# First operands of four stages of a streaming encoder prepared in the stage ahead of each

**Profiler page.** The page is one execution under the profiler, slowest core; times in us unless marked ns, Lnnn a source line. Parts: engine busy times, 40 slices in busy tenths (PEclk is TensorE's granted clock), DMA queues, the critical chain, the costliest instruction groups (busy, mean ns, idle before and its releaser), DMA issues. The chain is left out here.

```text
span 2847.8 us, 36169 instructions
## 1 busy us (share of the span) xinstructions
PE 2657.1 (93%) x14103; PEld 2332.6 (82%) x14103; DVE 1429.0 (50%) x2275; ACT 987.0 (35%) x1816; POOL 91.0 (3%) x197
## 2 busy tenths in 40 slices
PE   7998796999899899799589999999989999999998
PEld 6887564888789877688489999999978888888887
DVE  5873462433311455366466666667744444544444
ACT  4331222332322344344256555556631112221211
POOL 0003000000000000000000000000000000000001
PEclk9999998999999999899799999999999999999999
DMA  5444985344443543477853474374363333623332
GB/s 163 125 136 137 262 205 175 133 160 167 162 137 93 193 143 134 174 283 287 307 173 119 155 248 140 119 256 147 120 236 104 90 103 93 218 86 96 85 81 67
DMA packets 374628, 449.48 MB, mean 158 GB/s; under 512 B 83773, under 2 KB 315517, under 8 KB 371964
## 3 DMA queue, kind: packets, MB, share of 16 engines
q1 hardware_dynamic: 349708, 424.85, 46.9%
q0 software_dynamic: 4736, 13.11, 1.5%
q10 hardware_dynamic: 20016, 9.21, 1.1%
HBM read 295.16 MB, written 151.94 MB: 157 GB/s over the span
## 5 line engine op out<-in xcount | busy, mean ns | idle before, releaser
L81 PE MATMUL s_ps_acc<-s_ops,s_w_hi 128*128 128x384 f32 (+1 forms) x1344 | 441.0, 328 | 39.3 <-DMA s_ops<-scr_h 29.2
L82 PE MATMUL s_ps_acc<-s_ops,s_w_hi 128*128 128x384 f32 (+1 forms) x1344 | 440.3, 328 | 0.0
L83 PE MATMUL s_ps_acc<-s_ops,s_w_lo 128*128 128x384 f32 (+1 forms) x1344 | 440.2, 328 | 0.0
L81 PE MATMUL s_ps_acc<-s_w_hi,s_a_hi 128*128 128x512 f32 x1088 | 424.4, 390 | 12.9 <-DVE s_w_lo L2764 11.5
L82 PE MATMUL s_ps_acc<-s_w_lo,s_a_hi 128*128 128x512 f32 x1088 | 424.1, 390 | 0.0
L83 PE MATMUL s_ps_acc<-s_w_hi,s_a_lo 128*128 128x512 f32 x1088 | 424.0, 390 | 0.0
L2779 DVE TENSOR_TENSOR s_xs<-s_xs,s_ps_acc 128x1024 f32<-128x1024 f32 x136 | 165.8, 1220 | 388.5 <-PE s_ps_acc L83 388.4
L81 PEld LDWEIGHTS s_ps_acc<-s_ops,s_w_hi 128*128 128x128 f32 x1344 | 254.3, 189 | 40.9 <-DMA s_ops<-scr_h 29.9
L82 PEld LDWEIGHTS s_ps_acc<-s_ops,s_w_hi 128*128 128x128 f32 x1344 | 254.3, 189 | 0.0
L83 PEld LDWEIGHTS s_ps_acc<-s_ops,s_w_lo 128*128 128x128 f32 x1344 | 254.2, 189 | 0.0
L81 PEld LDWEIGHTS s_ps_acc<-s_w_hi,s_a_hi 128*128 128x128 f32 x1088 | 204.7, 188 | 55.9 <-issue 13.5
(11 more groups left out here) (351 smaller groups left out, 4482.4 us busy)
## 6 DMA issues: line engine op xcount, KB each, us to landing
s_raw<-in_w_up_dram SPq DMA_DIRECT2D x96, 512.0 KB, 5.0
s_a<-scr_a SPq DMA_DIRECT2D x64, 512.0 KB, 5.0
s_raw<-in_w_down_dram SPq DMA_DIRECT2D x64, 512.0 KB, 3.7
scr_h<-s_hs SPq DMA_DIRECT2D x17, 1792.0 KB, 8.0
scr_a<-s_c SPq DMA_DIRECT2D x32, 768.0 KB, 4.3
s_ops<-scr_h SPq DMA_DIRECT2D x28, 768.0 KB, 10.4
s_x<-in_x_prompt_dram SPq DMA_DIRECT2D x32, 512.0 KB, 5.0
scr_a<-s_c SPq DMA_DIRECT2D x16, 640.0 KB, 3.8
```

What stands on the lines that cost most here:

```text
L81: nc.tensor.matmul(out, w_hi, x_hi, start=first, stop=False, skip_group_check=onto)
L82: nc.tensor.matmul(out, w_hi, x_lo, start=False, stop=False, skip_group_check=onto)
L83: return nc.tensor.matmul(out, w_lo, x_hi, start=False, stop=last, skip_group_check=onto)
```

**Timings so far.**

| what | value |
| --- | --- |
| time, median of 3 runs | 2851.1 us (2848.25 to 2852.35) |
| time of the profiled execution | 2849.71 us |
| span of the profiled execution | 2847.8 us |
| TensorE busy with matmuls | 2657.1 us (93%) |
| VectorE busy | 1429.0 us (50%) |
| ScalarE busy | 987.0 us (35%) |
| DMA, mean over the span | 158 GB/s |

**Task.**

```python
h = rmsnorm(x, g_mix); z = h @ w_in                      # 2048 prompt rows + 8 streams x 16 rows, D = 1024
y_pool, new_hist = pool_mixer(z[..., :512], ...)         # windows 2/4/8/16
y_ssm, hr, hi = s5_mixer(z[..., 512:], ...)              # ends: y = gelu(y); y *= sigmoid(y @ w_glu + b_glu)
x = x + concat([y_pool, y_ssm]) @ w_out
k, v = mem_kv(mem_prompt, g_mem, w_k, w_v)               # 256 memory rows
x = x + cross_attn(rmsnorm(x, g_xattn), k, v, w_q, w_o)  # last step of it: o @ w_o
hm = rmsnorm(x, g_mlp)
x = x + square(relu(hm @ w_up)) @ w_down                 # hidden size 4096
return rmsnorm(x, g_final), states, k, v
```

**Change tried.** Memory regions and semaphores that live on across the ends of stages are added (`Between`, from the mixers on, and `Ahead`, from the attention on), and so is this:

- Mixers: the last eight slices of the values' second pass run behind the last group output and the transposes of the end states, and the third pass is spread over odd groups. `w_glu` is loaded and split there, and the first four blocks of the gate's input are loaded there. The gate's stage no longer loads or splits them.
- Attention: `w_o` and the first two tiles of the attended projection are loaded there.
- Attended projection: the raw up weights of the first chunk pair and the operands 0 and 1 of the first six tiles are loaded there; the first weight halves and the first pair of products are made there, ahead of the last tile's transposes. The last tile's operands are made in the up projection.
- Up projection: the first hidden block and the first chunk of `w_down` are loaded there, and the halves of the first block and of the first row of that chunk are made there.

The order of some instructions in the attended projection moves (halves of the operands ahead of the squares), and buffers are given other places.

```diff
+class Between:
+    COLUMNS = 12288
+    MORE = 4 * 4 * 2 * NC
+    def __init__(self, nc, lasting, base):
+        sem = lambda n: lasting.new("be_" + n)
+        at = lambda name, column, shape, dt: nc.alloc_sbuf_tensor_at("between_" + name, [P, *shape], dt, offset=base + 4 * column)
+        self.weights = at("weights", 0, [KD, D], F32)
...
+        self.glu, self.v = at("glu", 8192, [2, 4, DP], F32R), at("v", 12288 + KD, [4, 4, 2 * NC], F32)
+        self.glu_in, self.glu_hi, self.glu_lo, self.gate_in = sem("glu_in"), sem("glu_hi"), sem("glu_lo"), [sem(f"gate_in{i}") for i in range(4)]
+        self.kv_st = sem("kv_st")
...
-            return 8 + g // 2 if g < 8 and g % 2 else 16 + (g - 8) // 3 * 2 + (g - 8) % 3 if g >= 8 and (g - 8) % 3 < 2 else None
+            return 8 + g // 2 if g < 8 and g % 2 else 16 + (g - 9) // 2 if 8 <= g < 24 and g % 2 else None
...
+                sp.wait_ge(inj_mm, PAIRS)
+                sp.dma_start(glu_raw, io["w_glu"][0].rearrange("(k p) n -> p k n", p=P)).then_inc(between.glu_in, 16)
...
+                sp.wait_ge(late_st, STEP // 2 * 16)
+                sp.wait_ge(stored, 7 * STEP // 2 * 16)
+                sp.wait_ge(pooled_ok, 8)
+                for i in range(4):
+                    sp.dma_start(between.v[:, i], scr["y"][:, :, 2 * i:2 * i + 2].rearrange("m p j c -> p m (j c)")).then_inc(between.gate_in[i], 16)
...
+                act.wait_ge(between.glu_in, 16)
+                act.wait_ge(pooled_ok, 8)
+                nc.scalar.activation(between.glu[:, 0], glu_raw, ACT.Copy).then_inc(between.glu_hi, 1)
+                memory_pass(3)
...
+                dve.wait_ge(between.glu_hi, 1)
+                nc.vector.tensor_tensor(between.glu[:, 1], glu_raw, between.glu[:, 0].bitcast(F32), ALU.subtract).then_inc(between.glu_lo, 1)
...
+                memory_slices(24, 32)
...
-                sp.dma_start(glu_raw, io["w_glu"][0].rearrange("(k p) n -> p k n", p=P)).then_inc(glu_in, 16)
-                load_block(0)
-                load_block(1)
                 sp.dma_start(bias[:], io["b_glu"][0].rearrange("(m p) -> p m", p=P), allow_slow_non_contiguous=True).then_inc(bias_in, 16)
                 for k in range(4):
                     sp.dma_start(raw[:, k], w[k]).then_inc(raw_in[k], 16)
                 load_pools(0)
-                load_block(2)
-                load_block(3)
+                sp.wait_ge(between.kv_st, 6 * 16)
                 for k in range(4, KD):
...
-                dve.wait_ge(gluhi_ok, 1)
-                for k in range(4):
-                    nc.vector.tensor_tensor(glu_lo[:, k], glu_raw[:, k], glu_hi[:, k].bitcast(F32), ALU.subtract).then_inc(glulo_ok, 1)
...
+                    if s.i == len(tiles) - 1:
+                        sp.wait_ge(turned, keys_turn_of[STREAMS - 1, 1] + 2)
+                        for k in range(4):
+                            sp.dma_start(ahead.w_o[:, k], w[k]).then_inc(ahead.w_o_in[k], 16)
...
+                    if s.i == len(tiles):
+                        sp.wait_ge(sc_mm, place[STEP - 1] + 1)
+                        sp.wait_ge(klo_ok, 2)
+                        for i in range(2):
+                            sp.wait_ge(o_st[i], 16 * KD // 2)
+                        for i in range(2):
+                            sp.dma_start(ahead.source[:, i], scr["o"][i]).then_inc(ahead.source_in[i], 16)
+                        for k in range(4, KD):
+                            sp.dma_start(ahead.w_o[:, k], w[k]).then_inc(ahead.w_o_in[k], 16)
...
+        self.w_o, self.source = at("w_o", 0, [KD, D], F32), at("source", 10240, [2, KD, P], F32)
+        self.w_o_in, self.source_in = [sem(f"w_o_in{k}") for k in range(KD)], [sem(f"source_in{i}") for i in range(2)]
+        self.o_st, self.o_late = [sem(f"o_st{i}") for i in range(2)], sem("o_late")
+        raw, first = [at(f"up_raw{e}", 8192 * e, [2, 4, 256], F32) for e in range(2)], at("up_first", 10240, [2, 2, 512], F32R)
+        ops = at("up_ops", 2048, [2, 6, 2, 256], F32R)
+        self.up_raw = [[raw[e][:, x] for e in range(2)] for x in range(2)]
+        self.up_ops = [ops[:, i] for i in range(2)]
+        self.up_first = [[first[:, x, l] for l in range(2)] for x in range(2)]
+        self.up_raw_in = [[sem(f"up_raw{x}{e}") for e in range(2)] for x in range(2)]
+        self.up_ops_in = [sem(f"up_ops{i}") for i in range(7)]
+        self.up_whi, self.up_wlo, self.up_mm = sem("up_whi"), sem("up_wlo"), sem("up_mm")
+        raw, halves = at("down_raw", 2048, [4, D], F32), at("down_w", 8192, [2, D], F32R)
+        a_halves = at("down_a_halves", 0, [2, 4, 2, P], F32R)
+        self.down_raw = [raw[:, f] for f in range(4)]
+        self.down_a = at("down_a", 6144, [4, 2, P], F32)[:]
+        self.down_w_halves, self.down_a_halves = ([t[:, l] for l in range(2)] for t in (halves, a_halves))
+        self.down_raw_in, self.down_a_in = [sem(f"down_raw{f}") for f in range(4)], sem("down_a")
+        self.down_whi, self.down_wlo, self.down_ahi, self.down_alo = (sem("down_" + n) for n in ("whi", "wlo", "ahi", "alo"))
...
+                    if t == LAST:
+                        sp.wait_ge(ahead.o_late, 16)
...
+                def load_up_weights(x, e):
+                    sp.wait_ge(wlo_ok, KD)
+                    sp.dma_start(ahead.up_raw[x][e], up_weights(io)[x, e]).then_inc(ahead.up_raw_in[x][e], 16)
+                def load_up_operands(i):
+                    for j in range(2):
+                        sp.wait_ge(h_st[j], 16 * 3)
+                    src = scr["h2"][0:6].rearrange("t p l i c -> p t l i c")
+                    for l in range(2):
+                        sp.dma_start(ahead.up_ops[i][:, :, l].bitcast(F32), src[:, :, l, i]).then_inc(ahead.up_ops_in[i], 16)
...
-                load_source(0)
-                for k in range(KD):
-                    sp.dma_start(raw[:, k], w[k]).then_inc(raw_in[k], 16)
-                    if k == 1:
-                        load_source(1)
-                        load_x(0)
-                        load_x(1)
...
+                    if 10 <= t < 12:
+                        load_up_weights(t % 2, 0)
+                    if 12 <= t < 14:
+                        load_up_operands(t % 2)
+                    if 14 <= t < 16:
+                        load_up_weights(t % 2, 1)
...
+                    if t == LAST:
+                        act.wait_ge(slo_ok, TILES)
+                        for x2 in range(2):
+                            act.wait_ge(ahead.up_raw_in[x2][0], 16)
+                            nc.scalar.activation(ahead.up_first[x2][0].rearrange("p (k f) -> p k f", k=4), ahead.up_raw[x2][0][:, :, 0:P],
+                                                 ACT.Copy).then_inc(ahead.up_whi, 1)
...
-                take_normed(LAST)
-                operand_halves(LAST)
...
+                pe.wait_ge(ahead.up_ops_in[0], 32)
+                pe.wait_ge(x_ok, 2 * LAST)
+                for x2 in range(2):
+                    pe.wait_ge(ahead.up_wlo, x2 + 1)
+                    for k in range(4):
+                        rows, cols = slice(k * P, (k + 1) * P), slice(k * 64, (k + 1) * 64)
+                        hi, lo = ahead.up_first[x2]
+                        ins = product3(nc, acc[:, 1, x2, 0:6 * 64], hi[:, rows], lo[:, rows], ahead.up_ops[0][:, :, 0, cols], ahead.up_ops[0][:, :, 1, cols],
+                                       k == 0, k == 3)
+                    ins.then_inc(ahead.up_mm, 1)
                 turn(LAST)
...
-                load_weights(0, 0, 0)
-                load_operands(0, 0)
-                load_weights(0, 1, 0)
-                load_weights(0, 0, 1)
-                load_weights(0, 1, 1)
-                for i in range(1, 7):
+                for i in range(2, 7):
                     load_operands(0, i)
...
+                sp.wait_ge(mm, product(LAST, 1, 1))
+                sp.dma_start(ahead.down_raw[0], down_weights(io)[0, 0]).then_inc(ahead.down_raw_in[0], 16)
+                for x in range(2):
+                    sp.wait_ge(a_st[x], 16)
+                sp.dma_start(ahead.down_a.rearrange("p f h n -> p (f h) n"),
+                             scr["a"][0].rearrange("p f h n -> p (f h) n")[:, :, 0:P]).then_inc(ahead.down_a_in, 16)
+                for f in range(1, 4):
+                    sp.dma_start(ahead.down_raw[f], down_weights(io)[0, f]).then_inc(ahead.down_raw_in[f], 16)
...
+                        if (q, i) == (1, 0):
+                            act.wait_ge(operands_st[1], 16 * (TILES // 2))
+                            for a2, (place, part_) in enumerate(((0, slice(0, 1)), (3, slice(0, 2)))):
+                                out = last[:, place:place + 3:2] if a2 else last[:, 0:1]
+                                nc.scalar.activation(out.rearrange("p s (k c) -> p k s c", k=4), turned[a2][:, :, part_], ACT.Copy).then_inc(last_ok, 1)
+                        if (q, i) == (1, 3):
+                            act.wait_ge(last_sums, 4)
```

(75 more changed lines are left out.)

274 lines of the change are left out of this document (131 added, 143 removed).

**After the run.**

| | median | runs |
| --- | --- | --- |
| kernel before | 2848.51 us | 5 (2845.04 to 2852.35) |
| changed kernel | 2834.62 us | 5 (2831.92 to 2837.45) |

The account below looks back on a forecast made before the run. TensorE was taken to bound the kernel nearly everywhere, idling 83 us at four stage ends; savings of 17 + 7 + 17 + 7 - 2 = 46 us gave 2805 us, with 2786 to 2826 holding it 8 times in 10.

Parts of the forecast that it names:

- The waits at four stages' ends, 83 us, shrink: Before gate, attended, up and down projections TensorE idles 27.6, 14.7, 29.2 and 11.5 us for first operands; no matmul is removed.
- Gate: 17 us saved: Mixers' end: eight slices, 15 us, fill the 27.6 us wait and operand work moves ahead; 10.5 us stays, 17 saved.
- The term for the pooled rows: Mixers: outputs with fewer slices between them should wait 2 us more for the pooled rows.
- The gate's first operands are in place, so its stage goes on: Gate's start: operand loads and splits go ahead or shrink; the engines' meeting, one rounding and one subtraction stay, 10.5 us.
- Attended projection: 7 us saved: Before its first tile: weights and tiles are in place but still rounded after the meeting; 14.7 us falls to about 8.
- Up and down projection: 17 and 7 us saved: Up projection's wait partly covered, 12 of 29.2 us kept; down projection's falls to the meeting alone, about 4.5 us.
- The strongest way to the other side: Moved waits, late slice weights and queued loads give back all 46 us and another 10, near 2861 us; slower 0.04.

**Why the prediction was wrong.**

The change gained 13.9 us, 2848.5 to 2834.6, where 46 were forecast. **The main cause is that the loads issued early collided with stores that were due in the stage ahead, and in the mixers the wait that this made brought TensorE's clock down for some 37 us.** With nothing but the load of w_glu moved behind the mixers' stores the kernel took 2818.9 us; with nothing but the loads of w_o and of the attended projection's first two tiles moved behind the attention's stores it took 2822.2 us; with both, and w_out's first four rows and the gates' bias loaded ahead, it took 2801.7 us. These three moves give back 33 us, and the forecast had missed by 32.

- *The waits at four stages' ends, 83 us, shrink.* Right. Together they fell to about 25 us, further than forecast: the gate's is 6.1 us (10.5 forecast), the attended projection's 5.7 (8), the up projection's about 9.5 (12), the down projection's 3.6 (4.5).
- *Gate: 17 us saved, against 2 us of longer waits for the pooled rows.* This is the step that failed most. The gate's first product came 3.7 us later than before. The forecast took the mixers in front of it as they were. There ScalarE needed 4.56 us to issue the store of the values, which took 0.41 before, the pooled rows' store landed after 11.1 us in place of 6.5, and TensorE waited 5.65 us. The clock fell to 1.2 GHz with this wait, and the last outputs, from which the change had taken the slices of the values' pass, ran at it until those slices began, at 476.5 us. With w_glu's load behind the stores the wait was 0.76 us, the clock stayed at 2.4 GHz and the gate's first product came at 478.3 us in place of 497.6: 15.6 us earlier than before the change, where 17 less 2 were forecast.
- *The term for the pooled rows was the mis-sized one:* 2 us forecast, and with what the clock made of the wait 19. The forecast had no term for the clock.
- *The gate's first operands are in place, so its stage goes on.* Missed. ScalarE splits four rows of w_out and needs the bias before it turns to the gates, and both were still loaded in the stage. They had been hidden behind the loads and splits that went away. The wait moved there: the stretch from the gate's first product to the output projection's grew from 26.2 to 34.8 us. With the rows alone loaded ahead it stayed at 33.9; with the bias as well it was 26.3.
- *Attended projection: 7 us saved.* The wait in front of it fell from 11.7 to 5.7 us and one of 3.0 inside it went, but from the attention's first product to its own the kernel took 10.2 us longer than before. The w_o loads stood ahead of the stores of the attended rows, ScalarE waited up to 9.2 us for a free buffer, TensorE up to 7.7 us for ScalarE, and a batch of products took 10.6 us in place of 8.1 behind that wait. With these loads issued last, 12.3 us of the stretch came back and the next stage waited 0.5 us more.
- *Up and down projection: 17 and 7 us saved.* Right, and a little too small: their waits fell by 19.7 and 7.9 us. From the attended projection's first product to the down projection's the kernel took 37.4 us less, which also holds the 3.0 us from inside the attended projection, 3.2 from the last tile's transposes and 4.4 less of busy time. The loads made early there run beside long stretches of products that have their operands, and no wait for a store stands among TensorE's large waits there.
- *The strongest way to the other side* named three things: loads that stand in SyncE's queue ahead of due stores, waits that only move behind the first operands, and slices that wait for their weights. The first happened in the attention; in the mixers the delayed stores were in ScalarE's queue. The second happened in the gate. The third did not happen in the changed kernel. They were priced as giving back all of the gain, and given no share in the likeliest sum; by the stretches of the traces, loads ahead of due stores took 31.5 us (19.2 in the mixers, 12.3 in the attention) and the waits that moved 8.5; by the times of the whole kernel it was 33 together.

With all three moves the gain over the kernel before is 47 us, nearly the 46 of the forecast, but that is in part luck: in the profiled execution of that kernel 36.6 us of it lie between the attended projection's first product and the down projection's, where 24 were forecast, and the gate's first product came only 1.4 us earlier, where 15 were. A wait of 4.38 us for pooled rows in its mixers, the half clock behind it and the later landing of the gate's rows took the rest.

Part of ScalarE's stall came from a load that another engine had issued. The Trainium skill's page "DMA: Bandwidth & Descriptors", section "Issuing engines are not separate DMA queues", says that DMAs started by the scalar, sync or gpsimd engine run on the same 16 DMA engines and interleave. The trace agrees: with SyncE's 1 MB moved, ScalarE's issue fell from 4.56 to 2.54 us and its earlier store landed in 6.2 us in place of 11.1. What made the rest of the 2.54 us, against 0.41 in the kernel before, is open.

**What to carry to other kernels.**

Before a load is moved ahead of a stage's end, look at what else is due there: a store that frees a buffer on the path can be worth more than an early load, and the load can be issued behind the last such store and still be in time (in the attention 0.5 us more of waiting, for 12.3 us back). When an operand's loads and splits go away, ask what they hid: the next thing that the same engine waits for, however small, can now be the bound. And work that is moved out of a loop to fill a wait leaves the loop thinner: a wait of a few microseconds in it can then cost several times its length in clock (here 5.65 us of waiting and 19 us in all).

**What was not expected of the hardware.**

- At 1.2 GHz the last outputs of the mixers, with pool products among them, kept TensorE busy for 37.7 of 38 us by the records and the clock did not rise until the slices of the values' pass (four products of 128x512 each) ran. The same outputs ran at a granted clock of 1.00, busy for 19.3 of 20 us, when they were entered at 2.4 GHz. The kernels with w_o's loads moved, with w_out's rows loaded ahead, and with the bias as well show the same half clock (0.50 from 442 to 472 us, TensorE busy throughout). Where a wait had brought the clock down and a slice stood nearer, it came back sooner, but only once the slice had begun: in the kernel before (slice at 418.6 us, full clock from 421), with the slices put back (441.7, full clock before 447) and with all three moves (426.8, full clock from 431). So in these traces the outputs hold the clock and do not raise it, and the profile's busy time does not tell the two apart. The Trainium skill, page "TensorE: Matmul & The Clock Gate", section "Part 1: The HAM clock gate", says that the half rate is the default and that activity releases it. The trace agrees on the two levels (0.50 and 1.00 in the rows), but the busy time of the outputs alone did not release it here.
- Issuing one DMA held ScalarE for 4.56 us, where the same instruction took 0.41 us in the kernel before.
- A load of 2 KB, four elements for each partition, took 5.3 to 10.2 us to land in the eight traces.
